# Order of the groups within a weight unit that two sets of tokens share

## What was changed

In every unit that tile 3 and the samples share, other than the units of the output projection and of the second MLP matrix, the loop over the four groups becomes the outer one and the loop over the token sets the inner one. Where the order was T0 T1 T2 T3 S0 S1 S2 S3, it is T0 S0 T1 S1 T2 S2 T3 S3 (in the V and IH units, where the samples have one group: T0 S0 T1 T2 T3). The first unit of the MLP keeps its order. The buffers of the convolution are given out by another formula, and VectorE waits for the last reader of a padded buffer before it writes its first three columns. The number of matmuls, and what each computes, stays.

```diff
--- before.py
+++ after.py
@@ -211,7 +211,7 @@
 
     def p12(ctxs, lo, hi, place, pre=None, at=None):
         late = []
-        cv = 0
+        nth = 0
 
         def flush():
             if late:
@@ -221,45 +221,48 @@
             if at is not None and ui in at:
                 at[ui]()
             (m,) = take([UB[kind] + u])
-            for T in ctxs:
-                if kind in ("K", "Q", "QH"):
-                    k = slot(T, kind, u)
-                    for j in range(4):
-                        if kind == "QH":
-                            steps.append(("qh", T, u, j, group(m, "act"), k))
-                            flush()
-                        else:
-                            cv += 1
-                            c = count["conv"] = count["conv"] + 1
-                            was = {}
-                            for name, key in (("pad", (place, cv % 2)), ("acc", (place, cv % 3)), ("sg", (place, cv % 2))):
-                                was[name] = last.get((name, key))
-                                last[name, key] = c
-                            steps.append(("conv", T, kind, u, j, group(m, "act"), c, cv, place, was))
-                            flush()
-                            late.append(("silu", T, kind, u, j, c, cv, place, was, k))
-                        if T.p:
-                            tick(1.5 if kind == "QH" else 0.5)
+            ks = {T.id: slot(T, kind, u, kind == "FH" or kind in ("V", "IH") and not T.p) for T in ctxs}
+            for j in range(4):
+                for T in ctxs:
+                    k = ks[T.id]
                     if kind == "QH":
-                        steps.append(("qh.store", T, u, k))
-                elif kind in ("V", "IH"):
-                    k = slot(T, kind, u, not T.p)
-                    for b in range(T.blocks):
-                        if pre is not None and (kind, u) == P12U[0]:
-                            pre(b)
-                        steps.append(("tok", T, kind, u, b, group(m, "act"), k))
+                        steps.append(("qh", T, u, j, group(m, "act"), k))
                         flush()
                         if T.p:
                             tick(1.5)
-                    steps.append(("tok.store", T, kind, u, k))
-                else:
-                    k = slot(T, kind, u, True)
-                    for j in range(4):
+                        if j == 3:
+                            steps.append(("qh.store", T, u, k))
+                    elif kind in ("K", "Q"):
+                        cv = (3 * (((nth + 1) // 2 if len(ctxs) == 2 else nth) % 2) + 4 * (nth % 3)) % 6
+                        nth += 1
+                        c = count["conv"] = count["conv"] + 1
+                        was = {}
+                        for name, key in (("pad", (place, cv % 2)), ("acc", (place, cv % 3)), ("sg", (place, cv % 2))):
+                            was[name] = last.get((name, key))
+                            last[name, key] = c
+                        steps.append(("conv", T, kind, u, j, group(m, "act"), c, cv, place, was))
+                        flush()
+                        late.append(("silu", T, kind, u, j, c, cv, place, was, k))
+                        if T.p:
+                            tick(0.5)
+                    elif kind in ("V", "IH"):
+                        if j >= T.blocks:
+                            continue
+                        if pre is not None and (kind, u) == P12U[0]:
+                            pre(j)
+                        steps.append(("tok", T, kind, u, j, group(m, "act"), k))
+                        flush()
+                        if T.p:
+                            tick(1.5)
+                        if j == T.blocks - 1:
+                            steps.append(("tok.store", T, kind, u, k))
+                    else:
                         steps.append(("fh", T, u, j, group(m, "act"), k))
                         flush()
                         if T.p:
                             tick(1.5)
-                    steps.append(("fh.store", T, u, k))
+                        if j == 3:
+                            steps.append(("fh.store", T, u, k))
             if (kind, u) == ("Q", 1):
                 flush()
                 for T in ctxs:
@@ -326,13 +329,13 @@
             base = U_FF + part * 8
             for i in range(4):
                 (m,) = take([base + i])
-                for T in ctxs:
-                    if not T.p and part == 0 and i == 0:
+                first = part == 0 and i == 0
+                for T, j in [(T, j) for T in ctxs for j in range(4)] if first else [(T, j) for j in range(4) for T in ctxs]:
+                    if not T.p and first and j == 0:
                         drain("n")
-                    for j in range(4):
-                        steps.append(("relu2", T, part, i, j, group(m, "act")))
-                        if T.p:
-                            tick()
+                    steps.append(("relu2", T, part, i, j, group(m, "act")))
+                    if T.p:
+                        tick()
             tm_units(ctxs, list(range(base + 4, base + 8)), "aT", part, part == NPART - 1, done, squares and part == NPART - 1)
 
     def final_norm(T, b, place):
@@ -1415,6 +1418,8 @@
                 wc = lambda i: par[:, PO_WCONV + c16 * 4 + i:PO_WCONV + c16 * 4 + i + 1]
                 if not T.p:
                     dve.wait_ge(*Q["cconv"].at("cconv"))
+                if was["pad"]:
+                    dve.wait_ge(*vd.at("acc", was["pad"]))
                 COPY(pad[:, :, 0:3], hist[:, c16, :, :]).then_inc(*vd("head", c))
                 dve.wait_ge(*ad.at("free", g))
                 dve.wait_ge(*vd.at("head", c))
```

## The computation

```python
h = _rmsnorm(x, g_mix)
proj = h @ w_in
qk_pre, v_m, o_m, if_pre, f_h, i_h, q_h, g_h, gate_a, gate_b = jnp.split(proj, pts, axis=-1)
qk_pad = jnp.concatenate([conv_prev.astype(qk_pre.dtype), qk_pre], axis=1)
qk = jax.nn.silu(_causal_conv(qk_pad, w_conv, b_conv))
...
hm, C1, n1, m1 = _mlstm_chunkwise(q_m, k_m, vm, ig, lf_m, C0, n0, m0)
hm = _rmsnorm(hm, g_mnorm).reshape(B, T, D_M) * jax.nn.sigmoid(o_m.astype(f32))
y_a = hm.astype(x.dtype) @ w_branch_a
...
oh, S1 = _hgrn2_chunkwise(qh, k_h, vh, lf_h, S0)
oh = _rmsnorm(oh.reshape(B, T, D_H), g_hnorm) * jax.nn.silu(g_h.astype(f32))
y_b = oh.astype(x.dtype) @ w_branch_b
u = jax.nn.sigmoid(gate_a) * y_a + jax.nn.sigmoid(gate_b) * y_b
x = x + u @ w_out
h2 = _rmsnorm(x, g_ffn)
x = x + jnp.square(jax.nn.relu(h2 @ w_ff1)) @ w_ff2
```

## Baseline

| what | value |
|---|---|
| time, three runs | 4219.04, 4234.32, 4581.7 us; median 4234.32 us |
| span of the profiled execution (its own time is not listed apart) | 4208.3 us (slowest core) |
| PE (TensorE matmul) busy | 3990.5 us, 95% |
| DVE (VectorE) busy | 1355.8 us, 32% |
| ACT (ScalarE) busy | 1368.6 us, 33% |
| chain that ended last | PE 81%, DMA 9%, ACT 4%, DVE 4%, issue 2% |
| weight loads (wslot<-wu) | 512 issues of 1024 KB, median 15.0 us to landing |
| mean granted TensorE clock, slowest core | 0.98 |

### Profiler output for the unedited kernel

The page is one execution under the profiler, slowest core; times in us unless marked ns, Lnnn a source line. Parts: engine busy times, 40 slices in busy tenths (PEclk is TensorE's granted clock), DMA queues, the critical chain, the costliest instruction groups (busy, mean ns, idle before and its releaser), DMA issues.

```text
span 4208.3 us, 60470 instructions; the slowest of 8 cores (4187.5 to 4208.3 us)
## 1 busy us (share of the span) xinstructions
PE 3990.5 (95%) x22786; PEld 1937.9 (46%) x22786; DVE 1355.8 (32%) x2539; ACT 1368.6 (33%) x2736; POOL 273.4 (6%) x517
## 2 busy tenths in 40 slices
PE   6989789999999998999999989979999999999998
PEld 3444344444454443444544434444444445444554
DVE  4435353224234432142344222223532322310112
ACT  4446455203433331124233321143433311122212
POOL 0000000000000000000000000000000000000000
PEclk9989899999999999999999999989999999999999
DMA  9998889998988889988889899867998897778775
GB/s 183 195 200 164 191 173 174 205 176 156 166 168 157 153 157 202 157 164 148 170 148 164 154 194 162 160 141 144 174 162 161 184 183 124 130 123 136 130 132 125
DMA packets 125268, 682.92 MB, mean 162 GB/s; under 512 B 15120, under 2 KB 37656, under 8 KB 51000
## 3 DMA queue, kind: packets, MB, share of 16 engines
q0 software_dynamic: 73872, 536.94, 75.9%
q1 hardware_dynamic: 32384, 120.43, 8.5%
q10 hardware_dynamic: 18728, 21.70, 1.9%
HBM read 1157.17 MB, written 58.74 MB: 289 GB/s over the span
## 4 chain that ended last, share of the span: by engine, by line
PE 81%; DMA 9%; ACT 4%; DVE 4%; issue 2%; ACTq 0%; POOL 0%; DVEq 0%; SPq 0%; POOLq 0%
PE psb L801 45%; PE psb L813 29%; DMA wslot<-wu 6%; DMA rr<-qS 1%; PE psb L810 1%; DMA iS<-aa 1%; PE psb L920 1%; PE psb L886 1%; DVE rr L1370 1%; DVE Cm L1371 1%; PE psb L837 1%; DVE uh L1371 1%; DMA xt<-xp 1%; ACT rq L1163 1%; ACT rr L1291 0%
## 5 line engine op out<-in xcount | busy, mean ns | idle before, releaser
L801 PE MATMUL psb<-ht,wslot 128*128 128x512 bf16 x4096 | 918.5, 386 | 54.0 <-DMA wslot<-wu 39.0
L801 PE MATMUL psb<-uh,wslot 128*128 128x512 bf16 x4096 | 904.0, 380 | 7.4 <-DVE uh L1370 4.2
L813 PE MATMUL psb<-wslot,aa 128*128 128x512 bf16 x4096 | 900.1, 379 | 1.1 <-ACT rr L1169 1.1
L801 PEld LDWEIGHTS psb<-ht,wslot 128*128 128x128 bf16 x4096 | 403.2, 99 | 548.3 <-issue 91.1
L801 PEld LDWEIGHTS psb<-uh,wslot 128*128 128x128 bf16 x4096 | 395.9, 98 | 473.7 <-issue 14.1
L813 PEld LDWEIGHTS psb<-wslot,aa 128*128 128x128 bf16 x4096 | 395.6, 98 | 467.5 <-issue 4.3
L1370 DVE TENSOR_TENSOR xt<-psb,xt 128x512 f32<-128x512 f32 x320 | 221.1, 691 | 948.4 <-PE psb L813 948.1
L1680 POOL DMA_DIRECT2D wslot<-wu x512 | 272.6, 537 | 3877.9 <-PE psb L801 2366.4
L1163 ACT ACTIVATE rq<-psb 128x512 f32<-128x512 f32 (+1 forms) x320 | 166.9, 522 | 667.5 <-PE psb L801 656.7
L1370 DVE TENSOR_TENSOR rr<-psb,aa 128x512 f32<-128x512 f32 x128 | 88.5, 691 | 524.7 <-PE psb L801 524.7
L1152 ACT ACTIVATE aa<-psb 128x512 f32<-128x512 f32 x128 | 76.4, 597 | 531.2 <-PE psb L801 531.1
(11 more groups left out here) (255 smaller groups left out, 2939.4 us busy)
## 6 DMA issues: line engine op xcount, KB each, us to landing
wslot<-wu POOLq DMA_DIRECT2D x512, 1024.0 KB, 15.0
xt<-xp SPq DMA_DIRECT2D x26, 1024.0 KB, 26.6
yp<-xt SPq DMA_DIRECT2D x12, 1024.0 KB, 13.3
ht<-hS SPq DMA_DIRECT2D x5, 2048.0 KB, 30.2
fS<-aa SPq DMA_DIRECT2D x8, 1024.0 KB, 16.8
rr<-fS ACTq DMA_DIRECT2D x16, 512.0 KB, 16.5
vS<-aa SPq DMA_DIRECT2D x8, 512.0 KB, 12.1
kS<-aa SPq DMA_DIRECT2D x8, 512.0 KB, 13.1
```

What stands on the lines that cost most here:

```text
L801: ins = nc.tensor.matmul(out, lhsT=w(kw0 + i, j * 128, (j + 1) * 128), rhs=src[:, :, kc, :] if src.blocked else src[:, kc, 0:n], start=(i ...
L813: ins = nc.tensor.matmul(PSF(bank_of(g), 0, 512, m), lhsT=src[:, b, kc, :] if src.blocked else src[:, kc, b * m:(b + 1) * m], rhs=w(kc, 0, ...
```

## On the chip

The kernel needs nearly the same time, 0.21% less.

The changed kernel is faster by a fifth of a per cent: the ratio of its times to those of the kernel before is 0.9979, with a 95% interval of 0.9971 to 0.9987, about 9 us of 4227 us. Medians over 20 runs each are 4217.67 us and 4226.74 us. Some executions of either kernel run at a lower clock on one half of the chip or on both and take over 1.5% longer; the ratio leaves them out, and the fast runs alone (16 after, 14 before) have medians of 4214.96 us and 4222.26 us. The profiled execution took 4226.22 us, and its slowest core spans 4224.9 us; that is longer than the 4208.3 us of the profile before, because parts that the change doesn't touch differ, the first two input projections above all (each by 12 to 20 us from core to core within one execution). So the two traces are compared by stretches, as medians of eight cores.

The account below looks back on a forecast made before the run. The prediction took TensorE, busy 95% of the span, to bound the kernel. Its terms, 9 + 4 + 3 - 4, gave about 12 us won and a forecast of 4219 us, range 4200 to 4245 us.

Parts of the forecast that it names:

- Branch units: In a branch unit TensorE waits 2.3 us of 17.99 us for VectorE to empty banks; alternating gives back about 9 us over four.
- HGRN gate units: In the two HGRN gate units, whose banks VectorE also empties, alternating should give about 4 us.
- First MLP matrix: In the first MLP matrix, alternating should win back 3 us of TensorE's waits for ScalarE.
- Convolution units: In four convolution units the tile's silu precedes its next copy on ScalarE; 1 us lost per unit, 4 us in all.
- two pairs of banks: In convolution units, two pairs of banks hide most of ScalarE's estimated 5.5 us or more against TensorE's 3.9 us per pair.
- The way to the other side: Convolution chain fully exposed, 1.6 us on each of 16 pairs, plus 0.1 us per tile-sample switch, some 25 us; about 4260 us.

## Looking back

### Why the prediction was right

It gave 4219 us, 12 us won, by four terms: 9 us in the branch units, 4 in two gate units and 3 in the first MLP matrix, less 4 us lost in the convolution units. 4217.67 us and about 9 us were measured. The main cause: a burst of four short sample groups passed faster than ScalarE or VectorE could empty its banks, and TensorE waited behind it in most of the units that tile 3 and the samples share from the gates on; alternating removed those waits (-15.5 us over gates, branches, output projection and MLP), and made the convolution units slower (+12.4 us over the two stretches of shared input projections that hold them). The direction was reasoned out, but that the total came so close is luck: one term came to nothing, one was over twice as large, the loss three times as large, and 4.3 us came from a stretch that was not in the sum. The 12 us were also taken off 4231 us, and the kernel before measured 4226.74 us.

- **Branch units, 9 us forecast.** Right in mechanism and size. From its first group to the next unit's first group a branch unit took 17.6 to 18.0 us and now takes 15.68 us, what its matmuls need: 8.3 us over four.
- **HGRN gate units, 4 us forecast.** Nothing came of it. The bank waits went away, but TensorE then met weights that had not landed: the four gate units and the unit behind them took 92.7 us against 91.8 us (90.4 to 92.2 us in three variants of the changed kernel with the same order there, so the difference itself is not clear), and waits for weights there grew from 4.8 to 10.1 us, means of eight cores. The DMA engines were full in these units before and after, with a share of 1.01. That step counted a wait without asking what would end last once it was gone.
- **First MLP matrix, 3 us forecast.** Right mechanism, too small: the MLP gained 7.6 us, 6.6 us of it in the 15 alternated units. With the alternation in this matrix alone, the MLP's stretch fell from 480.6 to 472.8 us. The mis-sized term was a sum of idle marks, 11 of 0.28 us each. It left out four waits of the same kind that stand in another row, and the mark is less than the cost: a unit with a wait took 16.12 us and one without 15.68 us, so each of the 15 waits cost 0.44 us. The difference of 0.16 us is an overlap: the burst of samples is shown busy for 2.03 us, and where nothing waits the next group starts 1.87 us after the burst did; with a wait the 0.28 us come behind the full 2.03 us. The Trainium skill, "Perfetto Trace Analysis", section "Tensor Engine Instruction (MATMUL, LD_WEIGHTS)", says that the end of a matmul in the profile is computed and not observed; the trace agrees in that the shown end of the burst lies 0.16 us behind the start of the next group.
- **Convolution units, 4 us lost by forecast.** The mechanism was named rightly, the size was not: 12.4 us over four units, 3.1 us each. The step that failed is that ScalarE's lag of an estimated 5.5 us or more for a pair (a tile group and a sample group) is mostly hidden by "two pairs of banks". A pair took 6.35 us against 3.92 us of TensorE work, and four pairs in a row left TensorE with three waits behind the unit looked at, 5.7 us in all, where it had one of 2.3 us before. With the convolution units alone put back into bursts the two stretches returned to 86.8 and 85.1 us and the kernel reached 0.9945 of the time before. With buffers of their own for the samples the pair stayed at 6.2 us; with these and the sigmoid moved one more group back it fell to 5.01 us and the kernel to 0.9924 of the time before. So the cause is that the tile's sigmoid, which waits for VectorE's taps, stood ahead of the tile's next copy on ScalarE. The Trainium skill, "PSUM — Partial Sum Buffer", section "Engine vs sequencer instructions", says that ScalarE's queue is strictly first in, first out; the trace agrees: a tile's copy started at 1072.34 us, behind the sigmoid's last pass, though its matmuls had ended at 1067.50 us.
- **The third stretch of shared input projections** was left out of the sum and gained 4.3 us. Before, TensorE lost 7.6 us in one wait for ScalarE's sigmoid of the samples' forget gate; after, that wait is gone, but the wait of a background step of the recurrence for VectorE grew from 1.6 to 6.9 us. All of TensorE's idle time in this stretch fell from 13.0 to 10.5 us (means of eight cores); the other 1.8 us of the gain were not traced.
- **The way to the other side** had the convolution exposed in full, 1.6 us on each of 16 pairs, and 0.1 us on each switch between tile and samples. The two stretches with these pairs lost 12.4 us, 0.8 us a pair. No run shows a cost of a switch: a mixing-gate unit takes 15.68 us with two and with eight.

### What to carry to other kernels

A burst of short groups is not free because the engines behind it are idle on average: look at how long the engine that empties the banks still works on the long group ahead of the burst, and measure the cost start to start between units, not by the idle marks. When two streams are merged on one engine's queue, a step put "one group behind" is one group of the other stream behind, and no longer one of its own. Here the step that waits for another engine then stood ahead of the copy that frees the bank, and moving it back by one more group, with buffers to match, took the loss away. And a wait that is removed is won only where the next resource, here the weights, is ready.

### What the runs showed of the hardware

A wait for weights can cost more than itself. On core 4 of the changed kernel a tile group that usually takes 3.62 us took 5.30 us after 4.37 us of idle time and 6.36 us after 3.82 us, while one after 3.31 us took 3.61 us, so the length of the wait alone does not tell (timeline of TensorE):

```profile
3382.32 5.30 PE L804 MATMUL psb<-ht,wslot 128*128 128x512 bf16 x16 [4.37 <-DMA wslot<-wu]
...
3418.86 3.61 PE L804 MATMUL psb<-ht,wslot 128*128 128x512 bf16 x16 [3.31 <-DMA wslot<-wu]
...
3438.52 6.36 PE L804 MATMUL psb<-ht,wslot 128*128 128x512 bf16 x16 [3.82 <-DMA wslot<-wu]
```

The granted clock tells why (busy time in stretches of the same core: us, the engines' busy times, granted clock, DMA share, GB/s):

```profile
3382.30:3387.40 5.10, 5.08 (x16) 2.02 (x17) 1.20 (x2) 0.00 (x0) 0.00 (x0) 0.67 0.94 207
3387.90:3391.30 3.40, 3.40 (x23) 1.59 (x20) 0.95 (x2) 0.59 (x2) 0.00 (x0) 1.00 1.04 253
```

Over the slow group it was 0.67 on average, part at 1.2 and part at 2.4 GHz, and 1.00, the full 2.4 GHz, in the stretch after. The same shows in the kernel before: the first 64 matmuls after a wait for weights of 2.08 us took 15.48 us instead of 13.98 us, at a mean of 0.90.

The clock also fell behind a row of bank waits. Before, on core 2, TensorE ran the sample groups of a branch unit from 3453.83 to 3458.01 us with waits of 0.60, 0.54 and 0.17 us between them and 0.32 us behind, at a granted clock of 1.00; the unit behind took 15.66 us for its 64 tile matmuls instead of 13.98 us, at a mean of 0.89:

```profile
3453.80:3458.00 4.20, 2.60 (x65) 2.18 (x64) 2.92 (x11) 0.00 (x0) 0.00 (x0) 1.00 0.35 74
3458.00:3473.60 15.60, 15.59 (x68) 6.76 (x69) 0.69 (x4) 1.79 (x3) 1.06 (x2) 0.89 0.79 134
```

Of the first three branch units on each of the eight cores this happened behind three before and behind none after.
